# Scaled expert rows added to the residual in DRAM by an indirect DMA, and a last stage that only normalises

### Which function is being tuned?

```python
shift, scale, gate = adaln(c, ada_w[l, 1], ada_b[l, 1])
h = layer_norm(x) * (1.0 + scale) + shift
y = moe(h, router_w, router_b, exp_w1[l], exp_w3[l], exp_w2[l])
x = layer_norm(ALPHA * x + gate * y, ln_g[l, 1], ln_b[l, 1])
...
# moe: 16 experts, each token goes to 2 of them with weights that sum to 1
def expert_block(args):
    xblk, e = args
    return (jax.nn.silu(xblk @ w1[e]) * (xblk @ w3[e])) @ w2[e]
yb = lax.map(expert_block, (xb, blk_e)).reshape(P, D)
y = jnp.zeros((T + 1, D), h.dtype).at[tok_buf].add(yb * w_buf[:, None].astype(h.dtype))
```

### Which lines change?

The residual in DRAM gets 128 more rows, where the rows that pad a block go, and ScalarE multiplies it by ALPHA before it is stored. The row weights are brought into block order once, by 16 small matmuls ahead of the loop. In every turn VectorE, after its fifth chunk, takes the previous block's result from PSUM with both gates (two instructions of 128x512), and GpSimd adds the rows to the residual with an indirect DMA that accumulates; each waits until the one before has landed. ScalarE's copy of the result and its store go. `expert_rows` goes, with the zeros that were written there. The last stage loads the sums, takes statistics, and scales and adds the bias on TensorE.

```diff
-        y_d = nc.dram_tensor("expert_rows", [MAXBLK * P, D], F32)
-        x2_d = nc.dram_tensor("moe_residual", [S, D], F32)
+        x2_d = nc.dram_tensor("moe_residual", [S + P, D], F32)
...
+                sp.dma_start(x2_d[S:S + P, q * 256:(q + 1) * 256], zero1k[:, :]).then_inc(y_zero, 16)
...
-            sp.wait_ge(x2_out, 16 * NT)
-            for n_, src in enumerate((mod_d[10:12, :], ln_g[0, 1], ln_b[0, 1])):
-                row(comb_row(nturn, NT + n_), src, rowB_in)
-            x2r = EXP[:, bass.ds((nturn % NSLOT) * SLOT, NT * D)].rearrange("p (t d) -> p t d", t=NT)
-            sp.dma_start(x2r, x2_d.ap().rearrange("(t p) d -> p t d", p=P)).then_inc(x2_in, 16)
+            row(comb_row(nturn, 10), ln_g[0, 1], rowB_in)
+            nblk = sp.value_load(nblk_i[0:1, 0:1], min_val=16, max_val=31)
+            wait_reg(y_out, nblk * 16)
             for t in range(NT):
-                sp.wait_ge(*((comb_out, t + 1) if t < NT - 1 else (comb_last, 1)))
-                sp.dma_start(out.rearrange("a (t p) d -> t p (a d)", p=P)[t], r2[:, t % 4, :]).then_inc(res_out[t % 4], 16)
+                sp.dma_start(r2[:, t, :], x2_d[t * P:(t + 1) * P, :]).then_inc(r_in[t], 16)
+            for t in range(NT):
+                sp.wait_ge(comb_out, t + 1)
+                sp.dma_start(out.rearrange("a (t p) d -> t p (a d)", p=P)[t], r2[:, t, :]).then_inc(res_out[t % 4], 16)
...
+            pool.wait_ge(wt_ok, 1)
+            nc.gpsimd.tensor_tensor(Bw[:, :, :, :], bsel[:, :, :].unsqueeze(2).to_broadcast([P, 16, 3, MAXBLK]),
+                                    wtri[:, :, :].bitcast(F32).unsqueeze(3).to_broadcast([P, 16, 3, MAXBLK]), ALU.mult).then_inc(bw_ok, 1)
+            pool.wait_ge(gathered, 16)
+            nc.gpsimd.tensor_copy(idx_c[:, 0:1], idx_u[:, 1:2]).then_inc(idx_ok, 1)
+            pool.wait_ge(idx_ok, 2)
+            pool.wait_ge(xg_tr, 2)
+            gather(1)
...
+            def scatter():
+                nc.gpsimd.indirect_dma_start(
+                    out=x2_d.ap(), out_offset=bass.IndirectOffsetOnAxis(ap=idx_sc[:, 0:1], axis=0), in_=ysb[:, :], in_offset=None,
+                    compute_op=ALU.add).then_inc(y_out, 16)
+            def add_rows(c, first=False):
+                pool.wait_ge(gathered, c * 16 + 32)
+                nc.gpsimd.tensor_copy(idx_c[:, 0:1], idx_u[:, c + 2:c + 3] if first else idx_u[:, bass.ds(c + 2, 1)]).then_inc(idx_ok, 1)
+                pool.wait_ge(idx_ok, c + 3)
+                pool.wait_ge(xg_tr, c * 2 + 4)
+                if not first:
+                    pool.sem_inc(pool_go, 1)
+                gather(c + 2)
+                if not first:
+                    pool.wait_ge(y_out, c * 16)
+                nc.gpsimd.tensor_copy(w_c[:, :], wcol[:, c:c + 1] if first else wcol[:, bass.ds(c, 1)]).then_inc(w_ok, 1)
+                pool.wait_ge(y_a, c + 2)
+                nc.gpsimd.tensor_copy(idx_sc[:, :], idx_s[:, c:c + 1] if first else idx_s[:, bass.ds(c, 1)]).then_inc(wpool, 1)
+                pool.wait_ge(wpool, c + 6)
+                if not first:
+                    pool.sem_inc(pool_go, 1)
+                scatter()
+            add_rows(0, first=True)
...
+            with pool.Fori(1, last) as c:
+                add_rows(c)
...
-            def rows_of(t):
-                for k in range(2):
-                    nc.gpsimd.indirect_dma_start(
-                        out=yg[:, t % 4, k, :], out_offset=None, in_=y_d.ap(),
-                        in_offset=bass.IndirectOffsetOnAxis(ap=slot_u[:, k, t:t + 1], axis=0)
-                    ).then_inc(comb_in[t % 4], 16)
-            nturn = pool.value_load(nturn_i[0:1, 0:1], min_val=NSLOT, max_val=NE)
-            for t in range(4):
-                rows_of(t)
-            for t in range(NT):
-                if t + 4 < NT:
-                    pool.wait_ge(comb_mm, t + 1)
-                    rows_of(t + 4)
-                if t >= 1:
-                    pool.wait_ge(comb_norm, t)
-                    R = r2[:, (t - 1) % 4, :]
-                    nc.gpsimd.tensor_tensor(R, R, comb_row(nturn, NT + 2), ALU.add).then_inc(comb_out, 1)
...
+                act.wait_ge(post_v, POST * t + 14)
+                nc.scalar.activation(X2[:, t, :], X2[:, t, :], ACT.Copy, scale=ALPHA).then_inc(x2_scaled, 1)
...
-            act.sem_inc(y_out, 16)
-            act.sem_inc(y_a, 1)
-            def y_take(b):
-                act.wait_ge(chunk_used, b * NCH + NCH)
-                act.wait_ge(y_out, b * 16 + 16)
-                nc.scalar.copy(ysb[:, :], bank(5, BANK, 2)).then_inc(y_a, 1)
-            def y_send(b):
-                act.wait_ge(y_a, b + 2)
-                act.dma_start(y_d[b * P:(b + 1) * P, :] if isinstance(b, int) else y_d[bass.ds(b * P, P), :], ysb[:, :]
-                              ).then_inc(y_out, 16)
...
-                    if ch == 3 and not first:
-                        y_take(b - 1)
-                    if ch == 5 and not first:
-                        y_send(b - 1)
+                    if ch == 1 and first:
+                        act.wait_ge(idx_mm, 2)
+                        nc.scalar.copy(w96[:, :, :].rearrange("p a b -> p (a b)"), bank(5, 3 * MAXBLK)).then_inc(y_a, 1)
...
+            def diagonal(t):
+                act.wait_ge(comb_rs2, t + 1)
+                if t >= 2:
+                    act.wait_ge(comb_mm, t - 1)
+                nc.scalar.activation(diag[:, t % 2, :], ident[:, :], ACT.Copy, scale=rstd[:, t:t + 1]).then_inc(diag_ok, 1)
+            def result(t):
+                act.wait_ge(comb_mm, t + 1)
+                nc.scalar.copy(r2[:, t, :], bank(2 * (t % 4), BANK, 2)).then_inc(comb_out, 1)
...
+                act.wait_ge(comb, 4 * t + 3)
+                nc.scalar.activation(rstd[:, t:t + 1], mv[:, t, 1:2], ACT.Sqrt, bias=eps1[:, :]).then_inc(comb_rs, 1)
+                if t >= 1:
+                    diagonal(t - 1)
+                if t >= 2:
+                    result(t - 2)
...
+            wkf = wk[:, :, :].rearrange("p k t -> p (k t)")
+            ro(v.tensor_copy(wtri[:, :, 0], wkf))
+            ro(v.tensor_tensor(wtri[:, :, 1], wkf, wtri[:, :, 0].bitcast(F32), ALU.subtract))
+            v.tensor_copy(wtri[:, :, 2], ones[:, 0:16]).then_inc(wt_ok, 1)
...
+            def y_take(b):
+                dve.wait_ge(chunk_used, b * NCH + NCH)
+                dve.wait_ge(w_ok, b + 1)
+                v.scalar_tensor_tensor(ysb[:, 0:BANK], bank(5), w_c[:, 0:1], gateA[:, :], ALU.mult, ALU.mult)
+                v.scalar_tensor_tensor(ysb[:, BANK:D], bank(6), w_c[:, 0:1], gateB[:, :], ALU.mult, ALU.mult).then_inc(y_a, 1)
...
+                    if ch == 4 and not first:
+                        y_take(b - 1)
...
+            def inverse(t):
+                dve.wait_ge(comb_rs, t + 1)
+                v.reciprocal(rstd[:, t:t + 1], rstd[:, t:t + 1]).then_inc(comb_rs2, 1)
...
-                R = r2[:, t % 4, :]
-                dve.wait_ge(comb_mm, t + 1)
-                if t >= 4:
-                    dve.wait_ge(res_out[t % 4], 16 * (t // 4))
-                cb(v.tensor_tensor(R, bank(2 * (t % 4), BANK, 2), comb_row(nturn, NT), ALU.mult))
-                cb(v.scalar_tensor_tensor(R, comb_row(nturn, t), ALPHA, R, ALU.mult, ALU.add))
+                dve.wait_ge(r_in[t], 16)
                 for hf in range(2):
-                    cb(v.bn_stats(stat[:, t % 2, 6 * hf:6 * hf + 6], r2[:, t % 4, hf * 512:(hf + 1) * 512]), hf == 1)
+                    cb(v.bn_stats(stat[:, t % 2, 6 * hf:6 * hf + 6], r2[:, t, hf * 512:(hf + 1) * 512]), hf == 1)
                 cb(v.bn_aggr(mv[:, t, :], stat[:, t % 2, :]))
-                cb(v.tensor_scalar(rstd[:, t:t + 1], mv[:, t, 1:2], EPS, None, ALU.add), False)
-                cb(v.scalar_tensor_tensor(R, R, mv[:, t, 0:1], comb_row(nturn, NT + 1), ALU.subtract, ALU.mult), False)
-                dve.wait_ge(comb_rs, t + 1)
-                cb(v.reciprocal(rstd[:, t:t + 1], rstd[:, t:t + 1]), False)
-            dve.wait_ge(comb_norm, NT)
-            R = r2[:, (NT - 1) % 4, :]
-            v.tensor_tensor(R, R, comb_row(nturn, NT + 2), ALU.add).then_inc(comb_last, 1)
+                cb(v.scalar_tensor_tensor(r2[:, t, :], r2[:, t, :], mv[:, t, 0:1], comb_row(nturn, 10), ALU.subtract, ALU.mult), False)
+                inverse(t)
...
+            pe.wait_ge(bw_ok, 1)
+            for a in range(16):
+                last = mm(bank(5, 3 * MAXBLK), Aoh[:, a, :], Bw[:, a, :, :].rearrange("p a b -> p (a b)"), start=(a == 0), stop=(a == 15))
+            last.then_inc(idx_mm, 1)
...
-                pe.wait_ge(comb_in[t % 4], 32 * (t // 4 + 1))
-                pe.wait_ge(comb_w, NT + t + 1)
+                pe.wait_ge(comb, 4 * t + 4)
+                pe.wait_ge(diag_ok, t + 1)
                 if t >= 4:
-                    pe.wait_ge(comb, COMB * (t - 4) + 1)
+                    pe.wait_ge(comb_out, t - 3)
                 for n in range(2):
-                    for k in range(2):
```

(163 more changed lines are left out.)

### What does the profiler show before the change?

One profiled execution on the slowest core, in us unless ns is written; L12 is line 12 of the kernel. 1 busy time (PEld: TensorE's weight loads), 2 busy tenths in 40 slices (PEclk: granted clock), 3 DMA queues, 4 the chain that ended last, 5 costly groups with the idle time before them and its releaser, 6 DMA issues.

```text
span 1454.9 us, 19370 instructions
## 1 busy us (share of the span) xinstructions
PE 1308.5 (90%) x6536; PEld 1039.0 (71%) x6536; DVE 904.5 (62%) x1359; ACT 689.3 (47%) x1087; POOL 106.9 (7%) x86
## 2 busy tenths in 40 slices
PE   4899999999997888989989945999999999999962
PEld 2579888888874556778878844777777777777720
DVE  5521111111016666666678867999999999999848
ACT  3521111211216677750021113888888888888722
POOL 0000000000000000000000000111111111111064
PEclk9899999999998999999999976999999999999986
DMA  9321112223329631004453386789942565196163
GB/s 360 125 87 35 59 31 56 87 80 108 101 80 372 244 122 59 2 30 130 124 182 125 130 316 229 293 294 398 388 188 89 191 248 207 67 390 220 43 239 121
DMA packets 115069, 241.97 MB, mean 166 GB/s; under 512 B 15892, under 2 KB 45332, under 8 KB 112968
## 3 DMA queue, kind: packets, MB, share of 16 engines
q1 hardware_dynamic: 98568, 196.06, 37.9%
q0 software_dynamic: 6192, 22.55, 4.5%
q10 hardware_dynamic: 10256, 22.64, 4.0%
HBM read 198.16 MB, written 43.06 MB: 166 GB/s over the span
## 4 chain that ended last, share of the span: by engine, by line
PE 83%; DVE 10%; DMA 3%; issue 2%; ACT 1%; SPq 0%; DVEq 0%; POOL 0%; POOLq 0%; ACTq 0%
PE ps L1417 19%; PE ps L1419 19%; PE ps L1418 19%; PE ps L1687 4%; PE ps L1688 3%; PE ps L1691 3%; PE ps L1500 3%; DMA A<-in_ada_w_dram 2%; PE ps L1565 2%; PE ps L1525 2%; PE ps L1380 1%; DVE hh L1328 1%; PE ps L1485 1%; PE ps L1551 1%; PE ps L1677 1%
## 5 line engine op out<-in xcount | busy, mean ns | idle before, releaser
L1309 DVE TENSOR_TENSOR RL<-EXP,RH 128x1024 fp32r<-128x1024 f32 x312 | 367.5, 1219 | 11.0 <-ACT RH L843 8.6
L843 ACT CAST RH<-EXP 128x1024 fp32r x312 | 325.2, 1051 | 78.4 <-PE ps L1691 39.7
L961 DVE TENSOR_TENSOR WL<-WR,WH 128x2048 fp32r<-128x2048 f32 x20 | 45.8, 2291 | 238.6 <-ACT WH L709 238.6
L1417 PE MATMUL ps<-hTh,WH 128*128 128x512 f32 x480 | 188.0, 392 | 1.4 <-DVE hTl L976 1.4
L1418 PE MATMUL ps<-hTh,WL 128*128 128x512 f32 x480 | 187.6, 391 | 0.0
L1419 PE MATMUL ps<-hTl,WH 128*128 128x512 f32 x480 | 187.5, 391 | 0.0
L1417 PE MATMUL ps<-RH,xTh 128*128 128x512 f32 x416 | 162.6, 391 | 4.3 <-DVE RL L1309 4.3
L1419 PE MATMUL ps<-RL,xTh 128*128 128x512 f32 x416 | 162.5, 391 | 0.0
L1418 PE MATMUL ps<-RH,xTl 128*128 128x512 f32 x416 | 162.3, 390 | 0.0
L1417 PEld LDWEIGHTS ps<-hTh,WH 128*128 128x128 f32 x480 | 90.6, 189 | 21.0 <-issue 2.4
L1419 PEld LDWEIGHTS ps<-hTl,WH 128*128 128x128 f32 x480 | 90.6, 189 | 19.1
(11 more groups left out here) (296 smaller groups left out, 2219.2 us busy)
## 6 DMA issues: line engine op xcount, KB each, us to landing
EXP<-in_exp_w_dram SPq DMA_DIRECT2D x45, 2048.0 KB, 11.4
A<-in_ada_w_dram SPq DMA_DIRECT2D x8, 2048.0 KB, 14.1
WR<-in_w_in_dram SPq DMA_DIRECT2D x14, 1024.0 KB, 5.6
expert_rows<-ysb ACTq DMA_DIRECT2D x26, 512.0 KB, 4.5
gates<-gst ACTq DMA_DIRECT2D x32, 256.0 KB, 2.0
A<-in_ada_w_dram SPq DMA_DIRECT2D x8, 1024.0 KB, 11.7
expert_rows<-zero1k SPq DMA_DIRECT2D x4, 2048.0 KB, 18.9
gin<-gates SPq DMA_DIRECT2D x32, 256.0 KB, 2.9
```

What stands on the lines that cost most here:

```text
L843: nc.scalar.copy(RH[ch % 4][:, :], EXP[:, bass.ds(off + ch * 1024, 1024)]).then_inc(chunk_hi, 1)
L961: v.tensor_tensor(WL[ci % 2][:, :], WR[ci % 2][:, :], WH[ci % 2][:, :].bitcast(F32), ALU.subtract).then_inc(w_lo, 1)
L1309: v.tensor_tensor(RL[ch % 4][:, :], EXP[:, bass.ds(off + ch * 1024, 1024)], RH[ch % 4][:, :].bitcast(F32), ALU.subtract).then_inc(chunk_lo, 1)
L1417: mm(out_, lh, rh, start=first, stop=False)
```

### How fast was the old version?

| | |
|---|---|
| time, median of 3 | 1453.61 us |
| profiled execution, its own time / its span | 1457.03 us / 1454.9 us |
| busy share of the span: TensorE / VectorE / ScalarE / GpSimd | 90% / 62% / 47% / 7% |
| the chain that ended last: TensorE / VectorE / DMA / issue | 83% / 10% / 3% / 2% |
| start of `hh` in the last two blocks | 1356.77 and 1375.41 us |
| end of the last block's matmuls / end of the span | 1383.1 us / 1454.9 us |
| multiply by the column gate, start in the second and third tile behind the loop | 1406.30 and 1412.16 us (5.86 us a tile) |
| gather of a block's rows, from issue to landing, last nine blocks | 5.1 / 5.5 / 8.1 us (min / median / max) |

### What was expected?

It counted the loop's turn, with VectorE's slack barely enough, and the stretch behind the loop, paced by VectorE's tiles: -19 + 4 + 1 = -14 to -18 us, the +4 perhaps staying away, so 1437 us, 80% range 1424 to 1460.

### Did it help?

Change in run time: +0.46%.

| | before | after |
|---|---|---|
| time, median of 8 runs | 1454.99 us | 1462.14 us |
| ratio of after to before, 95% interval | | 1.0046 [1.0031, 1.0062] |
| profiled execution, its own time / its span | 1457.03 / 1454.9 us | 1462.14 / 1460.3 us |
| first product of halves in the loop (L1328, after: L1392) | 909.8 us | 914.1 us |
| last one | 1375.4 us | 1380.8 us |

The kernel got 0.5% slower. The medians lie 7.1 us apart, the spans of the two traces 5.4 us, as the traced execution of the kernel before was 2 us above its median. The traces split the 5.4 us: 4.3 us are lost ahead of the loop, 1.1 us in the 25 turns of it (465.6 to 466.7 us), and the stretch behind the loop, which was to give some 19 us, gives nothing. The 4.3 us hold for this pair of traces. Over seven traces GpSimd's first copy of the indices, which the change does not touch, came at 882.8 to 887.7 us.

A forecast was written before the change was run, and what follows sets the result against it.

The forecast's parts named there:

- The eight tiles behind the loop: Behind the loop: VectorE work falls from 5.86 us to 3.3 to 3.4 us a tile, eight tiles 27 us for 47.
- the 53 us of the forecast: Stretch behind the loop: 71.8 us before, less 20 and 3, plus 4, gives 53 us, about -19 us.
- The way in and out: Around the eight tiles: gates 1.4, scatter 9, load 3.5 us, 14 for 17 in all; way out about 4 us longer.
- The loop's turn: In the loop: two gate instructions, 1.25 to 1.4 us, fit VectorE's 1.6 us free; 0 to 0.3 us a turn, +4 us.
- The scatter: In the loop: a block's accumulating scatter has some 12 us to land before VectorE wants the next row weights; expected to fit.
- The strongest way to a slower kernel: In the loop: scatter exceeds 12 us, every turn waits, 2 us a turn give 1486 us; slower at all 0.17.
- Ahead of the loop: Before the loop: the small matmuls and their operand cost about +1 us.

### Why was the prediction wrong?

The kernel was to get 1.2% faster (1437 us) and got 0.5% slower: 1462.14 us against 1454.99 us, ratio 1.0046 [1.0031, 1.0062]. The main cause is the last stage's new work on TensorE: eight tiles take it 50.5 us without a pause, at half its clock, and that eats all that VectorE was relieved of. The stretch behind the loop is 71.9 us as it was 71.8, while the preparation ahead of the loop costs 4.3 us and the 25 turns 1.1 us.

**The eight tiles behind the loop: the step that failed.** The prediction took 3.3 to 3.4 us of VectorE work a tile as the pace and counted 27 us for the eight, where 47 us had been; diagonal, matmuls and copy were charged once, as a way out of 4 us, and the clock that TensorE would have was not asked for. VectorE's part was even shorter than that, 2.82 us a tile. (The forecast's own figures give less than it wrote: 5.86 us less 1.20, less 1.25 to 1.50 and less a small add of 0.15 us leave 3.0 to 3.3 us.) But the pace is the slowest engine's, and TensorE took 6.3 us a tile: per 512 columns 2.01 us for the diagonal and 1.15 us for the bias. The 50.5 us split as follows, by runs that changed one thing each:

- 21.2 us are the price of these products at the full clock with bias products of 128 rows (1.33 us for 512 columns, 16 times).
- 6.3 us more come with a bias product of one row even at the full clock: when products that nobody reads kept the clock up through the pause, the eight tiles took 27.5 us. Per 512 columns the diagonal took 1.05 us for 0.86 and the first bias product 0.43 for 0.23; the second took 0.23 in both.
- 23.0 us (50.5 - 27.5) are the half clock. TensorE stands still for 17.1 us ahead of the first tile (the last scatter, 5.9 us, the load, 3.4 us, and the first tile's statistics among it) and comes back at 0.50. In the kernel before it also came back at 0.50, after 11.9 us, but its matmuls all had 128 rows and the clock was 1.00 after some 4 us. With one-row products mixed in it stayed 0.50 for 50.5 us of unbroken work. How few rows it takes for that, no run shows: they had one or 128.

With the bias products made of 128 rows, nothing else changed, the kernel took 1437.8 us, 0.9864 [0.9838, 0.9889] of the one before. With the one-row products kept and TensorE kept busy through the pause by products that nobody reads, it took 1438.23 us in one run (the kernel before 1460.42 us beside it), clock 1.00 throughout. Without the bias products it took 1435.06 us in one run, and the clock rose too. The stretch behind the loop's last matmul was 45.5, 49.7 and 42.3 us in these three, for 71.9 us. So either of the two conditions removed, the cold start or the one-row products, gives the gain; both together cost it. That 1437.8 us is so near the 1437 us of the forecast is luck in part: the stretch was then 45.5 us and not the 53 us of the forecast, and the work ahead of the loop took more than its 1 us.

On such a stretch the Trainium skill, "TensorE: Matmul & The Clock Gate", section "What's actually happening", says that the throttled state is the default and that activity releases it. By that rule the clock had to rise in the first tiles. For products of 128 rows the traces agree (1.00 after some 4 us); for the mix with one row they do not, 0.50 for 50.5 us of busy TensorE, and the measurement decides. The same page's section "Why this matters for your kernels" says that a single product of few rows takes as long as one of 128. It speaks of 32 rows, which no run here had. Of two one-row products behind a product of 128 rows, the runs show 0.43 us for the first and 0.23 us for the second at the full clock, where each takes 0.23 us with 128 rows: the second agrees, the first does not.

**The way in and out: about right.** 14 us from the last matmul to the first statistics were forecast, 11.8 us measured (1388.4 to 1400.2): 1.4 us of gates, 6.9 us for the scatter with its issue where 9 were put, 3.4 us of load. This was near. From the first statistics to the first product of a tile it took 5.3 us more, and from the last product to the end 4.3 us.

**The loop's turn: right in mechanism, too dear.** Two gate instructions of 512 columns were to fit into VectorE's 1.6 us of slack, with 0 to 0.3 us lost a turn, +4 us in all. They take 0.74 us each; the wait ahead of the product of halves shrank from 1.27 to 0.53 us, the wait for ScalarE went, and 25 turns cost 1.1 us.

**The scatter: right.** It was given 12 us to land; it lands in 7.0 us (median), 10.3 at most, and VectorE's gate instructions wait for no scatter in the loop (GpSimd does, 23 times, 4.5 us at most). The strongest way to a slower kernel, turns that wait for it, did not come about; the kernel got slower in another way, which the prediction did not name.

**Ahead of the loop: mis-sized.** +1 us was forecast, 4.3 us measured. The small matmuls and their operand were put at 1 us together, without a path. They end at 895.56 us where the tables ended at 892.61 before, which is 3.0 us. From there to ScalarE's first chunk it takes 1.1 us longer (3.1 us for 2.0), with the two loads of the gates issued in between; that these loads cost the 1.1 us was not tried apart. The rest, 0.2 us, falls into the first block. Doubling the small matmuls (3.4 us more) brought the loop's first product of halves 3.4 us later behind GpSimd's first copy of the indices. That GpSimd's instruction held VectorE up by 3.0 us there lies beside the path: with that instruction put later, the tables ended 1.5 us ahead of the matmuls and the loop started no sooner. What would be left of the 4.3 us without the small matmuls on this path was not tried.

### What carries over to other kernels?

When work leaves the engine that sets the pace, price each engine's share of a tile at the clock that it will really have, and take the largest: a stage that TensorE enters after a pause is priced at half its clock until a trace shows the rise. A bias added by a one-row product is not small change: give the operand 128 rows (1/128 everywhere in the stationary operand, the bias on every partition), or keep TensorE busy through the pause. And what ends later than the routing tables delays the loop, however small each instruction is: the sixteen small matmuls, made twice, cost their whole 3.4 us once more.

### What did the runs show of the hardware?

- The granted clock stayed at 0.50 for 50.5 us in which TensorE never paused, with two one-row products after each diagonal product. The same products at a clock already up kept it at 1.00 for 27.5 us. With 128 rows in their place the clock rose after a pause of the same length (17.5 us for 17.1), and without them too.
- A product behind one of another number of rows took about 0.2 us longer at the full clock: the diagonal one 1.05 us for 0.86, the first one-row product 0.43 for 0.23. The one-row product behind another took 0.23. The whole set took 1.72 us for 512 columns against 1.33.
- GpSimd held VectorE up. Next to a GpSimd product of 2.8 us a VectorE add of 128x32 took 3.30 us for 0.28 (by the trace the add starts 0.5 us ahead of the product and ends with it); with GpSimd's product moved it took 0.33 us, and a comparison of 128x256 with two operands took 2.42 us for 0.42, while a reduction of 128x256 just ahead of it, beside the same product, kept its 0.42 us. The other way round the traces suggest the same, though no run changed it: in the loop GpSimd's copy of a 128x1 column next to VectorE's low chunks took 3.3 us in the middle case (L714, 25 times), where a copy of another 128x1 column, outside them, took 0.18 us:

```profile
1367.63 0.18 POOL L712 COPY w_c<-wcol 128x1 f32 x1 [0.87 <-DMA moe_residual<-ysb,idx_sc]
1375.28 3.30 POOL L714 COPY idx_sc<-idx_s 128x1 uint32 x1 [7.48 <-DVE ysb L1378]
```

The Trainium skill, "GPSIMD Engine Reference", section "8. Key points", says that GpSimd shares its SBUF interfaces with VectorE and contends with instructions that have two SBUF inputs or run in a 2-port mode. By that, the second case (two inputs) is expected, and the traces agree.
